# A streaming encoder's experts: contiguous 8 KB weight runs with strided transposes, and tokens' high and low halves in one stationary operand

## The chip, the cores and the metric

The kernel runs on one core of a Trainium2 chip. The metric is the device time of one execution in microseconds (us). The time before is the median of 3 runs.

## The reference, cut to what matters

The reference is one inference step of an encoder layer for 800 tokens: 272 positions of a prompt (256 and 16 meta tokens) and 8 running streams of 16. A projection, a gated convolution, a state-space mixer and an output projection come first. Then each token goes through a two-level mixture of experts: the best of 4 groups, and in it the best 2 of 8 experts, so 2 of 32.

```python
def hier_moe(v, w_coarse, w_fine, w_gate, w_up, w_down):
...
    hg = jnp.einsum('td,edf->tef', t, w_gate)
    hu = jnp.einsum('td,edf->tef', t, w_up)
    act = jax.nn.silu(hg) * hu * gates[:, :, None].astype(t.dtype)
    out = jnp.einsum('tef,efd->td', act, w_down)
```

Here `t` is 800 x 2048 in fp32, `w_gate` and `w_up` are 32 x 2048 x 256, `w_down` is 32 x 256 x 2048: 6 MB of weights for each expert. A final RMSNorm follows.

## The kernel before

The change lies in the stage of the experts. The kernel has routed each token to its two experts and stored the normalised rows in `vbuf`. For each expert `e` of 32, up to `C` = 52 rows are gathered into `xg` by GpSimd, transposed, multiplied by gate and up, put through Silu and product, transposed, multiplied by down, and scattered to `ybuf`. `CM` = 68 is the width of a padded token block.

Precision comes from split operands. Each weight unit of 1 MB (128 partitions x 2048 elements) arrives in one of six slots `mraw`, by a DMA from SP (`mload`, line 482). ACT rounds it to `mH` (`mhi_`, line 778) and DVE writes the rest to `mL` (`mlo_`, line 1643); `mHg`, `mLg` hold four units of gate and up, `mHd`, `mLd` two of down. Tokens are split in the same way: ACT writes `xTH` (`xh`, line 784) and DVE `xTL` (`xl`, line 1648), and for the activations `aTH` (`ah`, line 791) and `aTL` (`al`, line 1653). A product is then three passes: high weight with high and low tokens, low weight with high tokens (`PASSES`). A contraction of 2048 in 16 blocks gives 48 matmuls for gate and up (`gate_up`, line 1123; the gate's 256 columns and the up's 256 side by side in PSUM bank 0), and 24 for down (`down`, line 1145, four banks). A slot goes back to SP when `mlo` counts its unit.

Each engine runs its own list in order, and semaphores couple them. For each expert the order is:

- PE: transposes of `act_` of `e-1` (`at_`, line 1133), `gate_up(e)`, four batches of four transposes of the tokens of `e+1` (`xt_`, line 1111; two PSUM banks, so the third batch waits for the first `xl`), `down(e-1)`.
- ACT: `ah(e-1)`, two `mHd`, copy of the output `yo` of `e-2` (`y_out`, line 797), two `mHg` of `e+1` (after the first half of `gate_up(e)`), Silu of `e` (line 803), `xh(e+1)`, two more `mHg`.
- DVE: `al(e-1)`, two `mLd`, two `mLg`, the product `act_` of `e` (`am`, line 1661), `xl(e+1)`, two more `mLg`.
- GpSimd: gather of `e+1`, scatter of `e-2`. SP: the six weight units.

A unit of gate or up holds contraction rows k x 128 + p on partition p, so each run in memory is one row of 256 columns, 1 KB. A unit of down holds half of the columns of both row blocks, in runs of 4 KB.

Of the kernel before, what the change touches and what calls it, by code (L numbers as in the profile page):

```python
# [32 lines left out]
P = 128  # L33
# [15 lines left out]
def build(nc, ins, outs):  # L49
# [32 lines left out]
    with ctx:  # L82
# [38 lines left out]
        def at(name, off, shape, dt=F32):  # L121
            n = 4
            for s in shape[1:]:
# [89 lines left out]
        aTH = at("aTH", a_r + 2048, [P, 2, CM], F32R)  # L213
        aTL = at("aTL", a_r + 2048 + 1024, [P, 2, CM], F32R)
        slots = at("slots", a_k, [P, NE, 2], U32)
        idg = at("idg", a_k + 512, [P, 2], U32)
# [115 lines left out]
        xg_tr = sem("xg_tr")  # L332
        xh_done, xl_done = sem("xh_done"), sem("xl_done")
        silu_done, am_done, a_tr, ah_done, al_done = (sem("silu_done"), sem("am_done"), sem("a_tr"),
                                                      sem("ah_done"), sem("al_done"))
# [51 lines left out]
        w_o_v = w_o[0].rearrange("(k p) n -> p k n", p=P)  # L387
        w_gate_v = w_gate[0].rearrange("e (k p) n -> e p k n", p=P)
        w_up_v = w_up[0].rearrange("e (k p) n -> e p k n", p=P)
        w_down_v = w_down[0].rearrange("e (k p) n -> e p k n", p=P)  # L390
# [26 lines left out]
        def _(sp):  # L417
# [53 lines left out]

            def mload(n, src, k):
# [9 lines left out]
                sp.dma_start(mraw[s].rearrange("p (k c) -> p k c", k=k), src).then_inc(m_in[s], 16)  # L482

            def load_gu(n, e, half):
                mload(n, w_gate_v[e][:, half * UK:(half + 1) * UK, :], UK)
                mload(n + 1, w_up_v[e][:, half * UK:(half + 1) * UK, :], UK)
# [29 lines left out]
            with sp.If(over > 0):  # L516
                for x in range(8):
                    sp.wait_ge(sc_out[x], 16)
                sp.dma_start(oslots[0:C, :, :], tab.rearrange("(s i) v -> s i v", i=NITEM)).then_inc(osl_in, 16)
                for ps in range(1, MORE):  # L520
                    with sp.Fori(0, NE) as e:
                        n = e + (ps - 1) * NE
                        sp.wait_ge(o_ye, n + 1)
                        sp.dma_start(ogu[:, 0], w_gate_v[e]).then_inc(o_w, 16)
                        sp.dma_start(ogu[:, 1], w_up_v[e]).then_inc(o_w, 16)
                        sp.dma_start(odn[:, :, :], w_down_v[e]).then_inc(o_w, 16)
                sp.wait_ge(o_y, 16 * (MORE - 1) * NE)
# [25 lines left out]
        def _(act):  # L553
# [226 lines left out]
            def xh(e):  # L780

                for b in range(4):
                    act.wait_ge(xg_tr, e * 4 + b + 1)
                    act.activation(xTH[:, 4 * b:4 * b + 4, 0:C],
                                   PS[:, 2 + b % 2, 0:4 * CM].rearrange("p (k c) -> p k c", k=4)[:, :, 0:C],
                                   ACT.Copy).then_inc(xh_done, 1)
# [93 lines left out]
        def _(pe):  # L880
# [221 lines left out]
            MG, MD = (mHg, mLg), (mHd, mLd)  # L1102
            XT, AT = (xTH, xTL), (aTH, aTL)

            def xt_(e):

                pe.wait_ge(xg_in, e * 16 + 16)
                for b in range(4):
                    ge(pe, xl_done, 4 * e + b - 1)
                    for k in range(4):  # L1110
                        ins = pe.transpose(PS[:, 2 + b % 2, k * CM:(k + 1) * CM],
                                           xg[0:CM, (4 * b + k) * P:(4 * b + k + 1) * P], ident[0:CM, 0:CM])
                    ins.then_inc(xg_tr, 1)

            def gate_up(e, n0):

                pe.wait_ge(xl_done, e * 4 + 4)
                ge(pe, am_done, e)
                for half in range(2):
                    pe.wait_ge(mlo, n0 + 2 * half + 2)  # L1120
                    for k in range(UK):
                        for w, a in PASSES:
                            ins = pe.matmul(PS[0:CM, 0, 0:2 * DE], XT[a][:, half * UK + k, :],  # L1123
                                            MG[w][:, 2 * half:2 * half + 2, k * DE:(k + 1) * DE],
                                            start=half == 0 and k == 0 and (w, a) == (0, 0),
                                            stop=half == 1 and k == UK - 1 and (w, a) == PASSES[-1])
                    ins.then_inc(gu_full if half else gu_half, 1)
# [9 lines left out]
            def down(e, n0):  # L1137
                pe.wait_ge(al_done, e + 1)
                ge(pe, yo_done, e)
                pe.wait_ge(mlo, n0 + 2)  # L1140
                for c in range(4):
                    for k in range(2):
                        for w, a in PASSES:
                            o = k * (D // 2) + (c % 2) * 512
                            ins = pe.matmul(PS[0:CM, 4 + c, :], AT[a][:, k, :], MD[w][:, c // 2, o:o + 512],  # L1145
                                            start=k == 0 and (w, a) == (0, 0), stop=k == 1 and (w, a) == PASSES[-1])
# [24 lines left out]
            with pe.If(over > 0):  # L1171
                with pe.Fori(0, (MORE - 1) * NE) as n:
                    pe.wait_ge(o_x, n * 16 + 16)
                    for k in range(KD):
                        ins = pe.transpose(PS[:, 2 + k // 4, (k % 4) * CM:(k % 4 + 1) * CM],
                                           xg[0:CM, k * P:(k + 1) * P], ident[0:CM, 0:CM])
                    ins.then_inc(o_tr, 1)
# [23 lines left out]
        def _(dve):  # L1201
# [443 lines left out]
            def xl(e):  # L1645
                for b in range(4):
                    dve.wait_ge(xh_done, e * 4 + b + 1)
                    TT(xTL[:, 4 * b:4 * b + 4, 0:C], PS[:, 2 + b % 2, 0:4 * CM].rearrange("p (k c) -> p k c", k=4)[:, :, 0:C],
                       xTH[:, 4 * b:4 * b + 4, 0:C].bitcast(F32), ALU.subtract).then_inc(xl_done, 1)
# [12 lines left out]

# [4 lines left out]
            def body(e, first, last):  # L1667
# [59 lines left out]
        def _(pool):  # L1727
# [75 lines left out]
            pool.wait_ge(htr, ND2)  # L1803
            for x in (xTH, xTL, aTH, aTL):
                pool.memset(x[:, :, C:].bitcast(F32), 0.0).then_inc(pad_done, 1)
            pool.memset(act_[:, :], 0.0).then_inc(pad_done, 1)
# [99 lines left out]
```

## Time and profile before

| | |
|---|---|
| time, median of 3 runs | 1904.63 us (1904.34 to 1913.32) |
| profiled execution | span 1909.7 us, no time beside its span is given |
| busy: PE, DVE, ACT, GpSimd | 85%, 60%, 42%, 34% of the span |
| weights and other loads by SP's queue | 324.52 MB, 54.5% of the span of the 16 DMA engines |

The span is that of one execution recorded by the profiler. A row of PE (matmul) or PEld (load of a stationary operand) has a start and a modelled end, and consecutive matmuls overlap in it; the distance from start to start is what counts. PEclk is the granted clock of TensorE as a share of 2.4 GHz. In rows with an arrow, what stands behind it is what ended the wait.

### The profile page before, as it was taken

The numbers are of one execution on the slowest core, as the hardware profiler recorded it, in microseconds if no ns is written. First come the engines' busy times: TensorE is split into PE (matmuls) and PEld (weight loads), VectorE is DVE, ScalarE is ACT, GpSimd is POOL, SyncE is SP. The second block draws the span as 40 slices with busy tenths as digits, with TensorE's granted clock in tenths as the row PEclk, the third lists the DMA queues.
The fourth block names the chain that finished last, engine by engine and source line by source line (L and its number), as shares of the span: only waits on it lengthen the run. The fifth ranks groups of instructions, "written<-read, shape, count | busy, mean of one in ns | idle before, by whom it ended". The sixth has DMA issues, their size and how long they took to land.

```text
span 1909.7 us, 23968 instructions
## 1 busy us (share of the span) xinstructions
PE 1622.7 (85%) x8404; PEld 1341.0 (70%) x8404; DVE 1144.6 (60%) x1402; ACT 806.0 (42%) x757; POOL 653.4 (34%) x931
## 2 busy tenths in 40 slices
PE   1989898797898899999999992899999999999920
PEld 1888887696887799999999992555555555555510
DVE  3661766866855764333242226577777777777726
ACT  3313222222222223222232234577777777766722
POOL 1007989987978700400001112122222222122102
PEclk9998988897987999999999996899999999999965
DMA  7432322222322334843442336699999999999835
GB/s 138 106 111 68 100 78 87 85 74 67 110 68 86 91 111 129 174 132 110 128 136 89 110 110 209 221 340 344 350 344 341 350 337 342 333 347 334 295 104 132
DMA packets 282535, 344.58 MB, mean 180 GB/s; under 512 B 27192, under 2 KB 262200, under 8 KB 278644
## 3 DMA queue, kind: packets, MB, share of 16 engines
q1 hardware_dynamic: 269848, 324.52, 54.5%
q0 software_dynamic: 7344, 17.34, 3.4%
q10 hardware_dynamic: 5272, 1.84, 0.4%
q8 instruction: 36, 0.59, 0.1%
q14 instruction: 35, 0.29, 0.1%
HBM read 337.28 MB, written 20.54 MB: 187 GB/s over the span
## 4 chain that ended last, share of the span: by engine, by line
PE 49%; DVE 19%; issue 11%; DMA 9%; ACT 8%; POOL 3%; SPq 0%; DVEq 0%; POOLq 0%; ACTq 0%
PE PS L928 31%; PE PS L1145 8%; DVE spL L1209 3%; ACT mHg L778 3%; DVE mLg L1643 3%; PE PS L1123 3%; DMA mraw_b<-w_up 2%; PE PS L947 2%; DVE work L1234 2%; DVE st L1235 2%; ACT yo L797 2%; DMA yk<-ybuf 2%; DVE work L1233 2%; ACT mHd L778 1%; DVE work L1231 1%
## 5 line engine op out<-in xcount | busy, mean ns | idle before, releaser
L928 PE MATMUL PS<-uHL,spH 128*128 128x400 f32 x2560 | 687.7, 351 | 15.6 <-DVE spL L1209 13.0
L928 PEld LDWEIGHTS PS<-uHL,spH 128*128 128x128 f32 x2560 | 482.5, 192 | 27.2 <-issue 13.6
L1209 DVE TENSOR_TENSOR spL<-raw,spH 128x2048 fp32r<-128x2048 f32 x100 | 232.5, 2325 | 359.2 <-ACT spH L571 358.5
L928 PE MATMUL PS<-uHL,spL 128*128 128x400 f32 x1280 | 447.7, 350 | 0.0
L571 ACT ACTIVATE spH<-raw 128x2048 fp32r<-128x2048 f32 x100 | 191.3, 1913 | 488.3 <-PE PS L928 466.6
L928 PEld LDWEIGHTS PS<-uHL,spL 128*128 128x128 f32 x1280 | 246.4, 192 | 0.1
L1123 PE MATMUL PS<-mHg,xTH 128*68 128x512 f32 x512 | 203.2, 397 | 1.8 <-issue 0.9
L1123 PE MATMUL PS<-mHg,xTL 128*68 128x512 f32 x512 | 202.0, 395 | 0.0
L1123 PE MATMUL PS<-mLg,xTH 128*68 128x512 f32 x512 | 201.4, 393 | 0.0
L1643 DVE TENSOR_TENSOR mLg<-mraw_a,mHg 128x2048 fp32r<-128x2048 f32 x65 | 146.0, 2289 | 44.8 <-ACT mHg L778 44.8
L1643 DVE TENSOR_TENSOR mLg<-mraw_b,mHg 128x2048 fp32r<-128x2048 f32 x63 | 141.9, 2289 | 36.4 <-ACT mHg L778 36.4
L1818 POOL DMA_INDIRECT ybuf<-yo,ids x32 | 30.1, 940 | 334.9 <-ACT yo L797 291.3
L928 PE MATMUL PS<-tHL,spH 128*128 128x400 f32 x512 | 137.7, 351 | 4.3 <-DVE spL L1209 4.3
L1800 POOL TENSOR_TENSOR xt<-htok,g2b 100x1024 f32<-100x1024 f32 x8 | 19.1, 2385 | 332.3 <-DVE htok L1523 332.3
L1747 POOL TENSOR_TENSOR st<-st,work 128x200 f32<-128x200 f32 (+2 forms) x168 | 127.6, 760 | 13.2
L1746 POOL TENSOR_TENSOR st<-st,work 128x200 f32<-128x200 f32 (+2 forms) x168 | 117.5, 700 | 13.2
L778 ACT ACTIVATE mHg<-mraw_b 128x2048 fp32r<-128x2048 f32 x63 | 117.6, 1906 | 10.2 <-PE PS L1123 8.1
L778 ACT ACTIVATE mHg<-mraw_a 128x2048 fp32r<-128x2048 f32 x65 | 120.5, 1905 | 0.0
L1145 PE MATMUL PS<-mHd,aTH 128*68 128x512 f32 x256 | 105.7, 413 | 6.8 <-DVE mLd L1643 6.8
L1123 PEld LDWEIGHTS PS<-mLg,xTH 128*68 128x68 f32 x512 | 70.9, 138 | 47.9 <-issue 0.6
L1145 PE MATMUL PS<-mHd,aTL 128*68 128x512 f32 x256 | 104.4, 408 | 0.0
L1123 PEld LDWEIGHTS PS<-mHg,xTH 128*68 128x68 f32 x512 | 71.2, 139 | 47.3 <-issue 1.7
(290 smaller groups left out, 2380.3 us busy)
## 6 DMA issues: line engine op xcount, KB each, us to landing
raw<-w_in SPq DMA_DIRECT2D x64, 1024.0 KB, 5.9
mraw_a<-w_gate SPq DMA_DIRECT2D x33, 1024.0 KB, 10.1
mraw_b<-w_down SPq DMA_DIRECT2D x33, 1024.0 KB, 11.2
mraw_a<-w_up SPq DMA_DIRECT2D x32, 1024.0 KB, 11.3
mraw_b<-w_up SPq DMA_DIRECT2D x32, 1024.0 KB, 13.1
mraw_b<-w_gate SPq DMA_DIRECT2D x31, 1024.0 KB, 12.3
mraw_a<-w_down SPq DMA_DIRECT2D x31, 1024.0 KB, 10.8
raw<-w_o SPq DMA_DIRECT2D x16, 1024.0 KB, 5.4
```

The lines of the kernel that those rows point to most:

```text
L571: act.activation(spH[:, s, :], raw[:, s, :], ACT.Copy).then_inc(hi_done, 1)
L778: act.activation(mH[s], mraw[r], ACT.Copy).then_inc(mhi, 1)
L797: act.activation(yo[0:C, :].rearrange("p (n c) -> p n c", n=4), PS[0:C, 4:8, :], ACT.Copy).then_inc(yo_done, 1)
L928: ins = pe.matmul(PS[:, b + m, 0:T], PT[w][:, s, k * UW + m * P:k * UW + (m + 1) * P], rhs[:, a, k0 + k, :], start=first and k == 0 and (w ...
L947: pe.matmul(PS[:, B_BU + m % 3, 0:T], btc[32 * s:32 * s + 32, par, c, :], usc[32 * s:32 * s + 32, par, :], start=True, stop=True).then_inc ...
L1123: ins = pe.matmul(PS[0:CM, 0, 0:2 * DE], XT[a][:, half * UK + k, :], MG[w][:, 2 * half:2 * half + 2, k * DE:(k + 1) * DE], start=half == 0 ...
L1145: ins = pe.matmul(PS[0:CM, 4 + c, :], AT[a][:, k, :], MD[w][:, c // 2, o:o + 512], start=k == 0 and (w, a) == (0, 0), stop=k == 1 and (w, ...
L1209: dve.tensor_tensor(spL[:, s, :], raw[:, s, :], spH[:, s, :].bitcast(F32), ALU.subtract).then_inc(lo_done, 1)
L1233: cc(TT(w2, prev[:, ::-1], a2, ALU.mult))
L1643: TT(mL[s], mraw[rr], mH[s].bitcast(F32), ALU.subtract).then_inc(mlo, 1)
L1746: k(TT(cur, cur, t1, ALU.add))
L1747: k(TT(cur, cur, t2, ALU.add))
```

## The change

Gate and up weights are read with partition p holding rows p x 16 to p x 16 + 15, so that a unit is one run of 8 KB for each partition; down's units hold one row block with all columns, also 8 KB. The transposes of the tokens take every 16th column to match. `xTH` and `xTL` become one tile `xT` of 128 columns (high half in columns 0 to 63, low half in 64 to 127). A high-weight matmul uses all 128 columns and yields both token halves, in PSUM rows 0 to 63 and 64 to 127; a low-weight matmul uses the first 64 columns. ACT copies the lower rows to `gu` (`low_part`), DVE adds the upper ones (`gate_sum`), and Silu and product read `gu`. `xh(e+1)` and `xl(e+1)` stand ahead of Silu and product. `down` goes over the row blocks outermost and waits for each unit by itself.

```diff
-        xTH = at("xTH", a_k + 1152, [P, KD, CM], F32R)
-        xTL = at("xTL", a_k + 1152 + KD * CM * 4, [P, KD, CM], F32R)
+        XL = 64
+        xT = at("xT", a_k + 1152, [P, KD, P], F32R)
+        gu = at("gu", a_r + 3648, [P, 2 * DE])
...
-        w_gate_v = w_gate[0].rearrange("e (k p) n -> e p k n", p=P)
+        w_gate_v = w_gate[0].rearrange("e (p h k) n -> e h p (k n)", h=2, k=UK)
...
-                for h in range(2):
-                    mload(n + h, w_down_v[e][:, :, h * (D // 2):(h + 1) * (D // 2)], 2)
+                for k in range(2):
+                    mload(n + k, w_down_v[e][:, k, :])
...
-            def silu(e):
+            def low_part(e):
                 act.wait_ge(gu_full, e + 1)
                 ge(act, am_done, e)
-                act.activation(sg[0:C, :], PS[0:C, 0, 0:DE], ACT.Silu).then_inc(silu_done, 1)
+                act.activation(gu[0:C, :], PS[XL:XL + C, 0, 0:2 * DE], ACT.Copy).then_inc(cp_done, 1)
+
+            def silu(e):
+                act.wait_ge(gs_done, e + 1)
+                act.activation(sg[0:C, :], gu[0:C, 0:DE], ACT.Silu).then_inc(silu_done, 1)
...
+                low_part(e)
+                if not last:
+                    xh(e + 1)
                 silu(e)
                 if not last:
-                    xh(e + 1)
                     for h in range(2):
                         mhi_(n0 + 2 + h, e, 2 + h, None)
...
                         ins = pe.transpose(PS[:, 2 + b % 2, k * CM:(k + 1) * CM],
-                                           xg[0:CM, (4 * b + k) * P:(4 * b + k + 1) * P], ident[0:CM, 0:CM])
+                                           xg[0:CM, :].rearrange("c (p k) -> c k p", k=KD)[:, 4 * b + k, :],
+                                           ident[0:CM, 0:CM])
...
                 pe.wait_ge(xl_done, e * 4 + 4)
-                ge(pe, am_done, e)
+                ge(pe, gs_done, e)
...
-                        for w, a in PASSES:
-                            ins = pe.matmul(PS[0:CM, 0, 0:2 * DE], XT[a][:, half * UK + k, :],
+                        for w, m in ((0, P), (1, XL)):
+                            ins = pe.matmul(PS[0:m, 0, 0:2 * DE], xT[:, half * UK + k, 0:m],
                                             MG[w][:, 2 * half:2 * half + 2, k * DE:(k + 1) * DE],
...
-                pe.wait_ge(mlo, n0 + 2)
-                for c in range(4):
-                    for k in range(2):
+                for k in range(2):
+                    pe.wait_ge(mlo, n0 + 1 + k)
+                    for c in range(4):
...
+            def gate_sum(e):
+                dve.wait_ge(cp_done, e + 1)
+                TT(gu[0:C, :], PS[0:C, 0, 0:2 * DE], gu[0:C, :], ALU.add).then_inc(gs_done, 1)
...
-                TT(act_[0:C, :], PS[0:C, 0, DE:2 * DE], sg[0:C, :], ALU.mult).then_inc(am_done, 1)
+                TT(act_[0:C, :], gu[0:C, DE:2 * DE], sg[0:C, :], ALU.mult).then_inc(am_done, 1)
...
+                gate_sum(e)
+                if not last:
+                    xl(e + 1)
                 am(e)
                 if not last:
-                    xl(e + 1)
                     for h in range(2):
                         mlo_(6 + h, e, 2 + h)
```

## Rows read from the trace of the kernel before

**Rows 1.** Windows: from:to length, busy PE PEld DVE ACT POOL, PEclk, DMA, GB/s.

```profile
1300.00:1400.00 100.00, 94.10 (x470) 58.45 (x469) 80.17 (x62) 75.85 (x68) 22.26 (x21) 1.00 1.03 348
```

**Rows 2.** Chain that ended last, one expert: start us, us, what.

```profile
1271.14 0.38 DVE act__98 L1661
...
1272.60 5.54 PE PS L1145 x24
1278.14 0.14 PE PS L1133 x2
...
1288.06 1.76 DVE mLg L1643
```

**Rows 3.** Timeline of the next expert, ACT, then DVE, then PE: start us, us.

```profile
1289.36 0.38 ACT L803 ACTIVATE sg<-PS 52x256 f32<-52x256 f32 x1 [1.73 <-PE PS L1123]
...
1280.48 2.29 DVE L1643 TENSOR_TENSOR mLd<-mraw_a,mHd 128x2048 fp32r<-128x2048 f32 x1 [1.00 <-ACT mHd L778]
...
1285.86 4.50 DVE L1643 TENSOR_TENSOR mLg<-mraw_b,mHg 128x2048 fp32r<-128x2048 f32 x2 [0.88 <-ACT mHg L778]
1290.27 0.41 DVE L1661 TENSOR_TENSOR act__98<-PS,sg 52x256 f32<-52x256 f32 x1
...
1291.01 0.75 PE L1111 MATMUL PS<-ident,xg 68*128 68x68 f32 x8 [1.19 <-DVE xTL L1648]
```

**Rows 4.** Line 1661, all 32 products: idle before them, until what.

```profile
  ACT sg L803: 4.9, 1
```

**Rows 5.** Waits, 1200 to 1750 us: in total, times, longest.

```profile
ACT mHd L778 <- DMA mraw_b<-w_down: 1.4, 2, 0.8
ACT mHg L778 <- DMA mraw_b<-w_up: 1.3, 2, 0.9
```

**Rows 6.** Groups by line, 1200 to 1750 us: busy us, mean ns.

```profile
L1643 DVE TENSOR_TENSOR mLg<-mraw_b,mHg 128x2048 fp32r<-128x2048 f32 x56 | 126.0, 2289 | 33.4 <-ACT mHg L778 33.4
...
L797 ACT ACTIVATE yo<-PS 52x2048 f32<-52x2048 f32 x27 | 50.2, 1859 | 0.0
...
L1661 DVE TENSOR_TENSOR act__98<-PS,sg 52x256 f32<-52x256 f32 x28 | 11.5, 409 | 0.0
```

**Rows 7.** Windows around a wait of PE, then three pieces of the chain.

```profile
1227.40:1230.70 3.30, 0.01 (x1) 0.00 (x0) 3.30 (x5) 0.40 (x2) 0.00 (x0) 0.92 1.02 393
1230.70:1236.90 6.20, 6.17 (x21) 3.82 (x22) 3.79 (x5) 4.29 (x4) 1.20 (x2) 0.50 1.07 362
...
1230.72 1.17 PE PS L1111 x8
1231.89 7.92 PE PS L1145 x24
...
1757.29 8.07 PE PS L1145 x24
```

**Rows 8.** Chain: first product, last but one, and the last expert.

```profile
1212.88 0.41 DVE act__98 L1661
...
1796.69 0.37 DVE act__98 L1661
...
1803.80 11.08 PE PS L1123 x48
...
1827.27 7.41 PE PS L1145 x24
```

**Rows 9.** Groups of PE and its loads, then a timeline of line 893.

```profile
L1123 PE MATMUL PS<-mHg,xTL 128*68 128x512 f32 x512 | 202.0, 395 | 0.0
...
L928 PEld LDWEIGHTS PS<-uHL,spH 128*128 128x128 f32 x2560 | 482.5, 192 | 27.2 <-issue 13.6 <-DVE spL L1209 11.3 <-DVE uHL L1285 1.8
...
L1111 PEld LDWEIGHTS PS<-ident,xg 68*128 68x128 f32 x512 | 42.2, 148 | 74.3 <-DVE xTL L1648 46.1 <-DMA xg<-vbuf,idg 22.3
...
L947 PEld LDWEIGHTS PS<-usc,btc 32*128 32x128 f32 x128 | 27.6, 297 | 34.8 <-issue 18.5 <-ACT st L595 13.3 <-ACT usc L583 2.7
...
728.46 0.82 PE L893 MATMUL PS<-ident,fin 128*32 128x128 f32 x6
```

More of the change, by code:

```diff
@@ L387, in build @@
         w_o_v = w_o[0].rearrange("(k p) n -> p k n", p=P)
-        w_gate_v = w_gate[0].rearrange("e (k p) n -> e p k n", p=P)
-        w_up_v = w_up[0].rearrange("e (k p) n -> e p k n", p=P)
+        w_gate_v = w_gate[0].rearrange("e (p h k) n -> e h p (k n)", h=2, k=UK)
+        w_up_v = w_up[0].rearrange("e (p h k) n -> e h p (k n)", h=2, k=UK)
         w_down_v = w_down[0].rearrange("e (k p) n -> e p k n", p=P)
@@ L470, in _, with mload @@
             cursor = [0]
-            def mload(n, src, k):
+            def mload(n, src):
                 s = cursor[0] % MRAW
@@ L481, in mload @@
                 ge(sp, mlo, n - MRAW + 1)
-                sp.dma_start(mraw[s].rearrange("p (k c) -> p k c", k=k), src).then_inc(m_in[s], 16)
+                sp.dma_start(mraw[s], src).then_inc(m_in[s], 16)
             def load_gu(n, e, half):
-                mload(n, w_gate_v[e][:, half * UK:(half + 1) * UK, :], UK)
-                mload(n + 1, w_up_v[e][:, half * UK:(half + 1) * UK, :], UK)
+                mload(n, w_gate_v[e][half])
+                mload(n + 1, w_up_v[e][half])
             def load_d(n, e):
-                for h in range(2):
-                    mload(n + h, w_down_v[e][:, :, h * (D // 2):(h + 1) * (D // 2)], 2)
+                for k in range(2):
+                    mload(n + k, w_down_v[e][:, k, :])
             sp.wait_ge(ml_done, 4)
@@ L523, in _ @@
                         sp.wait_ge(o_ye, n + 1)
-                        sp.dma_start(ogu[:, 0], w_gate_v[e]).then_inc(o_w, 16)
-                        sp.dma_start(ogu[:, 1], w_up_v[e]).then_inc(o_w, 16)
+                        sp.dma_start(ogu[:, 0].rearrange("p (h k) n -> p h (k n)", h=2),
+                                     w_gate_v[e].rearrange("h p m -> p h m")).then_inc(o_w, 16)
+                        sp.dma_start(ogu[:, 1].rearrange("p (h k) n -> p h (k n)", h=2),
+                                     w_up_v[e].rearrange("h p m -> p h m")).then_inc(o_w, 16)
                         sp.dma_start(odn[:, :, :], w_down_v[e]).then_inc(o_w, 16)
@@ L1102, in _ @@
             MG, MD = (mHg, mLg), (mHd, mLd)
-            XT, AT = (xTH, xTL), (aTH, aTL)
+            AT = (aTH, aTL)
             def xt_(e):
@@ L1121, in gate_up @@
                     for k in range(UK):
-                        for w, a in PASSES:
-                            ins = pe.matmul(PS[0:CM, 0, 0:2 * DE], XT[a][:, half * UK + k, :],
+                        for w, m in ((0, P), (1, XL)):
+                            ins = pe.matmul(PS[0:m, 0, 0:2 * DE], xT[:, half * UK + k, 0:m],
                                             MG[w][:, 2 * half:2 * half + 2, k * DE:(k + 1) * DE],
-                                            start=half == 0 and k == 0 and (w, a) == (0, 0),
-                                            stop=half == 1 and k == UK - 1 and (w, a) == PASSES[-1])
+                                            start=half == 0 and k == 0 and w == 0,
+                                            stop=half == 1 and k == UK - 1, skip_group_check=True)
                     ins.then_inc(gu_full if half else gu_half, 1)
@@ L1139, in down @@
                 ge(pe, yo_done, e)
-                pe.wait_ge(mlo, n0 + 2)
-                for c in range(4):
-                    for k in range(2):
+                for k in range(2):
+                    pe.wait_ge(mlo, n0 + 1 + k)
+                    for c in range(4):
                         for w, a in PASSES:
-                            o = k * (D // 2) + (c % 2) * 512
-                            ins = pe.matmul(PS[0:CM, 4 + c, :], AT[a][:, k, :], MD[w][:, c // 2, o:o + 512],
+                            ins = pe.matmul(PS[0:CM, 4 + c, :], AT[a][:, k, :], MD[w][:, k, c * 512:(c + 1) * 512],
                                             start=k == 0 and (w, a) == (0, 0), stop=k == 1 and (w, a) == PASSES[-1])
@@ L1647, in xl @@
                     dve.wait_ge(xh_done, e * 4 + b + 1)
-                    TT(xTL[:, 4 * b:4 * b + 4, 0:C], PS[:, 2 + b % 2, 0:4 * CM].rearrange("p (k c) -> p k c", k=4)[:, :, 0:C],
-                       xTH[:, 4 * b:4 * b + 4, 0:C].bitcast(F32), ALU.subtract).then_inc(xl_done, 1)
+                    TT(xT[:, 4 * b:4 * b + 4, XL:XL + C],
+                       PS[:, 2 + b % 2, 0:4 * CM].rearrange("p (k c) -> p k c", k=4)[:, :, 0:C],
+                       xT[:, 4 * b:4 * b + 4, 0:C].bitcast(F32), ALU.subtract).then_inc(xl_done, 1)
             def al(e):
@@ L1803, in _ @@
             pool.wait_ge(htr, ND2)
-            for x in (xTH, xTL, aTH, aTL):
-                pool.memset(x[:, :, C:].bitcast(F32), 0.0).then_inc(pad_done, 1)
+            for x in (xT[:, :, C:XL], xT[:, :, XL + C:], aTH[:, :, C:], aTL[:, :, C:]):
+                pool.memset(x.bitcast(F32), 0.0).then_inc(pad_done, 1)
             pool.memset(act_[:, :], 0.0).then_inc(pad_done, 1)
```

8 lines of the change are left out of this document (6 added, 2 removed).

## The prediction

> **What bounds the kernel now.** I read the slices of the page first, then the windows of the stage of the experts, then the chain and the timeline inside one expert, then the waits. From about 1200 us on the kernel does one expert after another at an even pace. In a window of 100 us of that stage PE is busy 94% at a granted clock of 1.00 (2.4 GHz), and the DMA engines show a share of 1.03 [rows 1]. Both look like bounds, and the change eases both: gate and up go from 48 matmuls to 32, and the weights come in longer runs. So the question is whether either sets the pace.
>
> The chain says no. One turn of the loop, from one `act_` product on DVE to the next, is 1271.14 to 1290.27, 19.13 us (19.16 in most turns) [rows 2, 3]. It is made of four pieces: 1.46 us for the product, the first `xl` and the last eight transposes of the next expert's tokens; 5.54 us for the 24 matmuls of `down`; 7.72 us from the transposes of `act_` over `ah`, both `mHd`, `yo` and the first `mHg` on ACT; 4.41 us for the two `mLg` on DVE that stand ahead of the product [rows 2, 3]. These pieces fill the turn, and `gate_up` is in none of them: PE does it beside ACT's and DVE's pieces. It is nearly critical. In the timeline ACT sits idle 1.73 us before its Silu, waiting for `gate_up`, and the Silu ends at 1289.74; but the product starts at 1290.27, when DVE has done its second `mLg` [rows 3]. In the whole stage the product waited for the Silu once in 32 times, and that was the last expert [rows 4]. So some 0.5 us separate the two paths, and it is the one without `gate_up` that decides. The transfers decide still less: in 550 us ACT waited for `w_down` 1.4 us and for `w_up` 1.3 us [rows 5].
>
> **The change part by part.** *Gate and up.* 48 matmuls take 11.08 us [rows 8], 0.231 us each; 32 take 7.39 us. The 3.69 us do not shorten the turn, since `gate_up` is not in its path; they turn into idle time of PE. What is late next is the second half of `xt_`: its third batch waits for `xl` of the first batch, which DVE does behind the two `mLg` and now behind `gate_sum`. Today PE sits idle 1.19 us there [rows 3]. With `gate_up` ending 3.69 us earlier and `xl` no earlier, that becomes about 1.2 + 3.7 + 0.3 = 5.2 us in every turn, 6 us and more between matmuls with the transposes on either side.
>
> *The low half and the sum.* ACT's copy of 52x512: 0.38 us for 256 elements [rows 3] and 1.86 us for 2048 [rows 6] give 0.83 ns an element, so 0.59 us. It runs right after the second `mHg`, some 2 us before DVE is done with its `mLg`, and `gate_up` has ended by then, so that time hides it; uncovered it would cost its 0.59 us a turn. Behind it on ACT stand `xh` and the Silu; the first two `xh` still end before DVE is free. `gate_sum` on DVE: 0.41 us for 256 elements and 2.29 us for 2048 [rows 6] give 1.05 ns an element, so 0.68 us, and it takes the product's place in the path: +0.27 us a turn. The product itself moves behind the four `xl` and the Silu behind the four `xh`. Who waits for them is the transpose of `act_`, which PE reaches only after `down` (5.54 us), and the second pair of `mHg` and `mLg`, which start some 0.4 us later; DVE's idle 1.00 us before `mLd` [rows 3] covers that, and nothing is charged.
>
> *Weights.* As many transfers of the same size on SP's queue, with 8 KB where there was 1 KB or 4 KB in a run. ACT waits for them as good as never [rows 5], so a gain is worth at most those 2.7 us, and I take nothing; if they landed later instead, the cover is the time for which each waits in its slot. `down` in the new order has the same 24 matmuls, and its first half needs only one `mLd`: that matters in the last expert alone.
>
> *Strided transposes.* The stationary operand is now read with 64 bytes from column to column. No row has a strided load. From below: nothing, since the load of the same 128 columns takes 148 ns [rows 9]. From above: the slowest load of 128 columns, 297 ns [rows 9]; for the eight transposes in the path (the other eight lie in PE's idle time) 8 x 0.149 = 1.2 us. The operand is nearest to the first row, so I take 0.2 us. The Trainium skill (SBUF — State Buffer, Specifications) says that SBUF has lines of 16 bytes and that each access that crosses to a new line pays a penalty; every column is then another line, with no figure given. No run here shows it; by that rule the upper end would hold, 1.0 us a turn more, and the sum below would come to some 2012 us.
>
> *The clock.* This is the largest term. From 1227.40 us on PE waited 3.3 us at that same place; by the end of the wait the clock was down (mean 0.92), and it stood at 0.50 (1.2 GHz) for the next 6.2 us though PE was busy [rows 7]. The eight transposes then took 1.17 us in place of some 0.75, and `down` 7.92 us in place of 5.54 [rows 2, 7]. At 1757.29 `down` took 8.07 us after a like wait, and the last `down`, after a long one, 7.41 us [rows 7, 8]. I found no stretch of over 3 us without work for PE in this trace after which it was not at 0.50. A gap of 5.2 us in every turn should therefore bring the clock down in every turn, just ahead of the two pieces of PE that are in the path: 0.42 us for the transposes, and for `down` the mean of the three, 7.80 - 5.54 = 2.26 us. From below, with the clock soon back, half of it: 1.1 us; from above 8.07, so 2.53 us. `gate_up` runs when the clock is up again, and were it slow, it has the 5 us.
>
> **The sum.** A turn gains 0.27 + 0.20 + 0.42 + 2.26 = 3.15 us on 19.16. There are 30 turns from the first product to the one before the last, 1212.88 to 1796.69, that is 583.8 us, of which 30 x 19.16 = 574.8 are the even turns [rows 8]; the other 9.0 are the starting turn and the few with a slow clock, which the new price replaces. So +94.5 - 9.0 = +85.5. Outside the turns `gate_up` is in the path: in the last expert 3.69 us less; in the first half of expert 0 eight matmuls, 1.85 us, less; and the last `down` starts after one `mLd` in place of two (two of DVE's take 4.50 us [rows 3]): 2.25 us less. Together -7.8. That leaves +77.7 us. The profiled execution's span is 1909.7 us, 5 us above the median of the runs shown; I put the difference on the median: 1904.6 + 77.7 = 1982 us.
>
> **The rivals.** *Slower as above* (chance 0.75). With the bounds, a turn gains 0.27 + 0 + 0.42 + 1.1 = 1.8 us to 0.27 + 1.0 + 0.42 + 2.53 = 4.2 us: 1941 to 2014 us.
>
> *Alternating operands fill the gap* (0.13). A matmul with 128 columns follows one with 64 all through `gate_up`. If the loads no longer hide, a pair could cost up to its load and its whole length one after the other: 192 ns, the load of 128 columns, plus 395 ns [rows 9]: 32 x 0.587 = 18.8 us. If `gate_up` comes to between 11 and 12.3 us, the gap is today's, the clock holds, and the turn gains only 0.27 us, or 0.47 with the strided loads: 1904.6 + 8 to 14 - 2 (the last `down`) = 1911 to 1917 us. Beyond 12.3 us it enters the path, at 18.8 us 6.5 us a turn, 2110 us. Against it: six transposes whose operands go between 32 and 128 columns took 0.82 us together, at most 0.14 us each [rows 9], against 0.09 us for each of the eight of one width [rows 3]: little room for a pause. The Trainium skill (TensorEngine Tiling (Array Packing), Tiling Modes) states that a change of the tiling mode drains TensorE. If 64 columns count as another mode, that is this rival's cause, and some 0.12 us for each of the 32 would give its 1911 to 1917 us. No run here shows it so far.
>
> *The clock holds* (0.03). Then the turn gains 0.47 us and 1904.6 + 14 - 8 = 1911 us. The rows of the wait at 1227 us speak against it.
>
> *Faster: PE's own work or the DMA engines set the pace* (0.09). The 94% and the share of 1.03 speak for it. A turn would then shrink until DVE, busy 80.2 us in 100 [rows 1], 15.4 us a turn, is full with its 0.68 us more: 16.1 us at best, 1904.6 - 92 - 8 = 1805 us; half of that, 1855 us, is likelier. It decides from the point at which the product waits for the Silu or the transfers rather than for `mLg`; the margin is 0.5 us, but the one wait in 32 speaks against it.
>
> The measurement can tell about 0.5%, 9.5 us, from no change. Faster 0.09, the same 0.10 (the clock holds, and half of the second rival), slower 0.81 (the forecast and the other half). The range takes in the lower rivals and most of the likeliest: 1905 to 2014 us; the likeliest alone 1941 to 2014.
>
> **What would show it.** In the profile after: PE idle about 5 us before the second eight transposes of each expert, with `xTL` as releaser; a granted clock well below 1.00 over the stage, 0.50 during most of `down`; `down` near 7.8 us, 32 matmuls of `gate_up` in 7.4 us; a turn of 22.3 us; ACT's copy 0.59 and DVE's sum 0.68 us; the DMA share below 1. I am wrong if the turn is under 19 us, if the clock stays at 1.00, or if `gate_up` takes over 10 us.

## The result, and the profile after

The kernel after takes 1973.78 us in the median of 4 runs (1972.77 to 1976.59), the kernel before 1907.91 us beside it on the same chip (4 runs, 1904.34 to 1913.32). The ratio is 1.0336, 95% interval 1.0312 to 1.0361: 66 us slower. The forecast was 1982 us, 1905 to 2014. The profiled execution of after took 1972.77 us with a span of 1971.0.

The page first: two rows of its slices, the granted clock and the share of the DMA engines, each in 40 parts of the span.

```profile
PEclk9998898798898999999999976788878888888875
DMA  7332322222232336543343336888888888889734
```

The stage of the experts fills the slices from the 25th on. The clock reads 7 or 8 tenths in nearly all of them, and the DMA share 8. A window of that stage and four pieces of one turn show both (columns as in [rows 1]; the third column from the right is the granted clock).

```profile
1300.00:1400.00 100.00, 81.17 (x349) 53.93 (x348) 72.72 (x60) 69.53 (x65) 19.00 (x18) 0.84 0.85 305
...
1402.25:1405.25 3.00, 1.00 (x9) 0.86 (x7) 2.78 (x2) 2.95 (x5) 2.54 (x2) 0.90 1.02 410
1405.25:1407.89 2.64, 0.00 (x0) 0.00 (x0) 2.64 (x4) 0.20 (x1) 0.00 (x0) 0.50 0.97 335
1407.89:1411.40 3.51, 3.51 (x14) 2.35 (x15) 1.32 (x4) 2.64 (x4) 1.19 (x2) 0.50 1.00 378
1411.40:1415.90 4.50, 4.50 (x22) 2.79 (x21) 4.33 (x2) 1.95 (x2) 0.00 (x0) 0.99 0.53 173
```

PE was busy 94% at a clock of 1.00 before [rows 1] and is busy 81% at 0.84 now. In the turn, 1.00 us of transposes is followed by 4.64 us of nothing; the clock is at 0.50 by the middle of that, and stays there through the next 3.5 us of work. The timeline of the same turn says what PE waits for (the counterpart of [rows 3]).

```profile
1402.25 1.00 PE L1123 MATMUL PS<-ident,xg 68*128 68x68 f32 x8
...
1404.26 0.59 ACT L809 ACTIVATE gu<-PS 52x512 f32<-52x512 f32 x1
...
1406.88 0.68 DVE L1672 TENSOR_TENSOR gu<-PS,gu 52x512 f32<-52x512 f32 x1
...
1407.89 1.17 PE L1123 MATMUL PS<-ident,xg 68*128 68x68 f32 x8 [4.64 <-DVE xT L1661]
```

The copy is done at 1404.85, two microseconds before DVE comes to the sum. The second eight transposes wait for the first `xl`, which follows that sum. The chain runs on from there; two turns of it (the counterpart of [rows 2]):

```profile
1406.88 0.68 DVE gu L1672
1407.56 0.29 DVE xT L1661
...
1407.89 1.17 PE PS L1123 x8
1409.06 6.72 PE PS L1157 x24
...
1421.66 1.81 ACT mHg L784
...
1427.90 0.68 DVE gu L1672
...
1428.92 1.17 PE PS L1123 x8
1430.09 8.03 PE PS L1157 x24
```

The ring is the one of before, with `gate_sum` in the product's place and a slower `down`: 6.72, 8.03 and, in a third kind of turn, 7.18 us, where it was 5.54 [rows 2]. The 32 products make 31 turns; the 28 in the middle, the third to the thirtieth, take 21.62 us on the mean. Before they took 19.16 mostly, and 19.45 on the mean with some longer ones among them. `gate_up` has 32 matmuls in 7.42 us and is in no turn of the chain. The waits of the stage, 1250 to 1750 us (total, times, longest), name the same place and no wait of ACT for weights:

```profile
PE PS L1123 <- DVE xT L1661: 108.2, 23, 4.8
```

### The profile page after: what moved, and what is told of

Same layout as the page of the kernel before. It is cut to its first block, busy times and chain, and to the rows that moved or that the text cites. A ratio compares the mean times of both kernels' runs of the same rounds, so it can differ in the third digit from the quotient of the medians.

```text
span 1971.0 us, 23037 instructions
## 1 busy us (share of the span) xinstructions
PE 1580.6 (80%) x7892; PEld 1345.4 (68%) x7892; DVE 1170.7 (59%) x1434; ACT 826.5 (42%) x789; POOL 654.0 (33%) x931
## 4 chain that ended last, share of the span: by engine, by line
PE 50%; DVE 16%; issue 14%; ACT 9%; DMA 5%; POOL 3%; SPq 1%; ACTq 0%; DVEq 0%; POOLq 0%
PE PS L940 31%; PE PS L1157 11%; DVE spL L1222 3%; ACT mHg L784 3%; ACT mHd L784 3%; PE PS L959 2%; PE PS L1123 2%; DVE work L1247 2%; DVE st L1248 2%; ACT yo L803 2%; DVE work L1246 1%; DMA yk<-ybuf 1%; DMA raw<-w_in 1%; DVE work L1244 1%; DMA raw<-w_ssm_out 1%
## 5 line engine op out<-in xcount | busy, mean ns | idle before, releaser
L1136 PE MATMUL PS<-mHg,xT 128*128 128x512 f32 x512 | 207.7, 406 | 0.9 <-issue 0.9
L1136 PE MATMUL PS<-mLg,xT 128*64 128x512 f32 x512 | 204.7, 400 | 0.0
L1123 PE MATMUL PS<-ident,xg 68*128 68x68 f32 x512 | 69.5, 297 | 168.2 <-DVE xT L1661 144.5
L1123 PEld LDWEIGHTS PS<-ident,xg 68*128 68x128 f32 x512 | 64.5, 205 | 177.2 <-DVE xT L1661 149.0
L1136 PEld LDWEIGHTS PS<-mHg,xT 128*128 128x128 f32 x512 | 98.4, 192 | 48.7 <-issue 3.7
L1157 PE MATMUL PS<-mHd,aTH 128*68 128x512 f32 x256 | 126.5, 494 | 5.7 <-ACT yo L803 5.7
L1767 POOL TENSOR_TENSOR st<-st,work 128x200 f32<-128x200 f32 (+2 forms) x168 | 125.6, 748 | 13.2
L1157 PE MATMUL PS<-mHd,aTL 128*68 128x512 f32 x256 | 122.6, 479 | 0.0
L1157 PE MATMUL PS<-mLd,aTH 128*68 128x512 f32 x256 | 121.0, 473 | 0.0
```

The source lines that it names most:

```text
L1123: ins = pe.transpose(PS[:, 2 + b % 2, k * CM:(k + 1) * CM], xg[0:CM, :].rearrange("c (p k) -> c k p", k=KD)[:, 4 * b + k, :], ident[0:CM, ...
L1136: ins = pe.matmul(PS[0:m, 0, 0:2 * DE], xT[:, half * UK + k, 0:m], MG[w][:, 2 * half:2 * half + 2, k * DE:(k + 1) * DE], start=half == 0 a ...
L1767: k(TT(cur, cur, t2, ALU.add))
```

## The experiments

| kernel | median us | ratio to before, 95% | mean turn us | clock, DMA share at 1300 to 1400 us |
|---|---|---|---|---|
| before | 1906.71 to 1911.27 | | 19.45 | 1.00, 1.03 |
| after | 1973.78 | 1.0312 to 1.0361 | 21.62 | 0.84, 0.85 |
| e1: after, PE's gap filled | 1921.64 | 1.0031 to 1.0070 | 19.80 | 1.00, 0.91 |
| e2: weights' part alone | 1942.37 | 1.0110 to 1.0166 | 20.52 | 0.95, 0.90 |
| e3: merged operand alone | 1970.08 | 1.0271 to 1.0315 | 21.59 | 0.85, 0.98 |
| e4: after, lists reordered | 1876.53 | 0.9783 to 0.9825 | 18.24 | 0.97, 0.95 |
| e5: strided transposes alone | 1939.60 | 1.0138 to 1.0175 | 20.45 | 0.95, 1.02 |
| e6: long runs alone | 1904.87 | 0.9970 to 0.9997 | 19.17 | 1.00, 0.94 |
| e7: e4 with short runs | 1908.79 | 0.9982 to 1.0022 | 19.42 | 0.95, 1.05 |
| e8: before, lists reordered | 1910.46 | 0.9991 to 1.0039 | 19.45 | 0.98, 1.04 |
| e9: after, second order | 1852.93 | 0.9684 to 0.9733 | 17.66 | 0.91, 0.99 |
| e10: e8 with the weights' part | 1900.63 | 0.9959 to 0.9985 | 19.09 | 1.00, 0.93 |
| e11: e9, gap filled | 1847.03 | 0.9668 to 0.9714 | 17.60 | 0.98, 0.99 |

Each ratio is to runs of the kernel before beside it on the same chip, and the first row has their medians. The mean turn is that of the 28 turns in the middle, from product to product, in the profiled execution.

**e1, the gap of PE filled.** Is it the idle time and its clock, or the new work?

```diff
                 for b in range(4):
+                    if b == 2 and not isinstance(e, int):
+                        pe.wait_ge(al_done, e - 1)
+                        pe.wait_ge(mlo, 6 * e - 2)
+                        for x in range(18):
+                            pe.matmul(PS[0:CM, 1, :], aTH[:, 0, :], mHd[:, 0, 0:512], start=True, stop=True)
```

> The kernel after, with 18 matmuls of down's shape (512 columns, result not used) put into PE's idle time ahead of the third batch of token transposes, in 28 of the 30 turns; nothing else is changed. In the trace after, that idle time is 4.64 us, and `gate_up` takes 7.42 us for 32 matmuls, 0.23 us each, so 18 of them take 4.2 us and just fit. Theory (the loss is TensorE's clock, which falls to 0.50 because of that idle time): the clock stays at 1.00, `down` goes back to 5.5 us, and a turn is that of before plus what stays of the new work in the path, 19.16 + 0.27 (sum in place of the product) + 0.25 (last eight transposes, 1.00 us in place of 0.75) = 19.7 us in place of 21.6: 1974 - 28 x 1.9 = 1920 us, 1910 to 1932. Rival 1 (the new work itself, copy, sum and strided loads, makes the loss): 1965 us or more, with the clock restored. Rival 2 (the clock falls for another reason): 18 matmuls at half the clock take 8.3 us in a gap of 4.6, and the time rises above 1974, up to 2080 us.

Measured: 1921.64 us, 52 us less than after with more work. One turn in its windows (from the first eight transposes to `down`, then `down`), and the second eight in its timeline:

```profile
1428.10:1435.03 6.93, 6.27 (x36) 4.31 (x36) 5.68 (x6) 3.69 (x6) 2.73 (x2) 1.00 0.96 350
1435.03:1440.60 5.57, 5.57 (x28) 3.37 (x26) 4.11 (x5) 4.26 (x4) 1.29 (x2) 1.00 0.83 344
```

```profile
1433.92 1.11 PE L1128 MATMUL PS<-ident,xg 68*128 68x68 f32 x8 [0.66 <-DVE xT L1666]
```

The clock stays at 1.00 and `down` takes 5.6 us. The turn of 19.80 us is 19.16 + 0.27 for the sum + 0.36 for the eight strided transposes (1.11 in place of 0.75). Rival 1 falls: the new work costs 0.63 us a turn, the idle time and what it does to the clock the other 1.8. Rival 2 falls too, since the time went down.

**e2 and e3, each half alone.** e2 puts the 8 KB runs, the strided transposes and the new order of `down` into the kernel before; e3 takes them out of the kernel after. The core of e2's diff against before (e3's is its reverse, against after):

```diff
-        w_gate_v = w_gate[0].rearrange("e (k p) n -> e p k n", p=P)
+        w_gate_v = w_gate[0].rearrange("e (p h k) n -> e h p (k n)", h=2, k=UK)
...
-                                           xg[0:CM, (4 * b + k) * P:(4 * b + k + 1) * P], ident[0:CM, 0:CM])
+                                           xg[0:CM, :].rearrange("c (p k) -> c k p", k=KD)[:, 4 * b + k, :],
+                                           ident[0:CM, 0:CM])
```

> The kernel before with the weights' part of the change alone: runs of 8 KB, strided transposes, `down` over the row blocks outermost; 48 matmuls in gate and up, no copy and no sum. Theory: `gate_up` keeps its 11.1 us, PE has no new idle time, the clock stays at 1.00, and only the last eight transposes grow, from 0.75 to 1.00 us: 30 x 0.25 = 7.5 us more, about 2 us less in the last `down`: 1905 to 1916 us. Rival (the weights' part carries the loss of 66 us): 1960 us or more. Rival (longer runs relieve the transfers, and these set part of the pace): below 1900 us.

> The kernel after with the weights' part undone: runs of 1 KB and 4 KB, transposes of adjacent columns, one wait ahead of `down`; 32 matmuls in gate and up with the copy and the sum. Theory: the idle time of PE comes from the 32 matmuls, so the clock falls as in the kernel after and the time is nearly the same, 1966 to 1980 us, the last eight transposes still at 1.17 us. The DMA share, 1.03 at a turn of 19.16 us before, would be about 0.9. Rival (strided loads or the order of the runs make a good part of the loss): 1910 to 1945 us.

e3 came as expected: 1970.08 us. The merged operand alone makes nearly the whole loss. Only the DMA share did not come down with the longer turn: 0.98, where about 0.9 had been expected. Its transposes, of adjacent columns, in the timeline:

```profile
1420.17 0.66 PE L1121 MATMUL PS<-ident,xg 68*128 68x68 f32 x8
...
1425.83 1.17 PE L1121 MATMUL PS<-ident,xg 68*128 68x68 f32 x8 [5.00 <-DVE xT L1658]
```

At the low clock eight of them take 1.17 us, as the strided ones do in the kernel after; at the full clock 0.66 against 1.00.

e2 missed: 1942.37 us, some 30 us above the expectation, with all of `gate_up` in place. Its timeline and windows in one turn:

```profile
1422.90 0.99 PE L1113 MATMUL PS<-ident,xg 68*128 68x68 f32 x8
1424.74 1.11 PE L1113 MATMUL PS<-ident,xg 68*128 68x68 f32 x8 [0.86 <-DVE xTL L1651]
```

```profile
1422.90:1425.85 2.95, 2.09 (x18) 1.94 (x17) 2.10 (x5) 1.41 (x4) 0.00 (x0) 1.00 1.02 375
1425.85:1429.25 3.40, 3.40 (x10) 1.78 (x8) 1.90 (x3) 3.36 (x3) 1.20 (x2) 0.52 0.99 417
```

PE idles only 0.86 us, less than before's 1.19 [rows 3], and yet the clock is down (mean 0.52) from early in `down` on, which then takes 7.1 us. That happens in 18 of the 28 turns in the middle; turns with it take 21.1 us, those without 19.5. So a second thing lowers the clock, and it is in the weights' part.

**e5 and e6, the weights' part split.** e5 has only the strided line of the diff above in the kernel before, e6 the rest of e2.

> The kernel before with the strided transposes alone: the 16 transposes of an expert's tokens take every 16th column; the weights keep their runs of 1 KB and 4 KB and their order of rows, so that tokens and weights no longer match in the contraction and the output is another one. The kernel with the weights' part alone came to 1942 us, 31 us above before, where 1905 to 1916 had been expected: in two of three of its turns the clock fell to 0.50 early in `down`, which then took 6.9 to 7.1 us in place of 5.6. Theory S (the strided transposes do it: between the last matmul of gate and up and `down` PE has 0.99 + 0.86 + 1.11 us of strided transposes and idle time there, where before it is 0.66 + 1.19 + 0.75): the same falls here, 1932 to 1952 us. Rival (the 8 KB runs, or `down` over the row blocks outermost, do it): no falls, 30 x 0.36 us for the last eight transposes at most, 1908 to 1922 us.

> The other half of the weights' part alone: the kernel before with 8 KB runs and `down` over the row blocks outermost, and transposes of adjacent columns as before; tokens and weights no longer match in the contraction, so the output is another one. Theory S (the strided transposes lower the clock): the clock is that of before, 0.97 to 1.00 in the stage, a turn takes 19.16 us or a little less, and about 2 us less go into the last `down`: 1896 to 1912 us; no turn waits for a transfer, before or here, so the longer runs give nothing. Rival (runs or `down`'s order do it): 1930 us or more.

e5 takes 1939.60 us with the turns of e2, e6 1904.87 with every middle turn between 19.14 and 19.20 us. The strided transposes do it, not the runs. The timeline of e6 beside that of e2:

```profile
1427.72 0.66 PE L1113 MATMUL PS<-ident,xg 68*128 68x68 f32 x8
1429.56 0.75 PE L1113 MATMUL PS<-ident,xg 68*128 68x68 f32 x8 [1.17 <-DVE xTL L1649]
```

Here the transposes are short, the idle time is longer, and the clock holds. From the end of `gate_up` to `down` PE has 2.6 us of transposes and idle time in e6, 2.95 in e2 and e5. Long runs do have an effect: the turns of 20 to 22 us that the kernel before shows now and then are gone, and the mean turn is 0.28 us shorter, 8 us over the stage. In that execution the first product came 5.6 us later than before, and between the medians only 3.6 us are left, less than 0.5%. e6 doesn't part the runs from `down`'s new order; what speaks for the runs is the chain of the kernel before, shown with e7 and e8.

**e4, e7 and e8, the order of the lists.** If two `mHg` and two `mLg` in the ring set the pace, they can be moved out of it.

```diff
                 if not (first or second):
                     y_out(e - 2)
                 n0 = 4
-                if not last:
-                    for h in range(2):
-                        mhi_(n0 + h, e, h, (gu_half, e + 1))
                 low_part(e)
...
-                    for h in range(2):
-                        mhi_(n0 + 2 + h, e, 2 + h, None)
+                    for h in range(4):
+                        mhi_(n0 + h, e, h, None)
...
-                if not last:
-                    for h in range(2):
-                        mlo_(4 + h, e, h)
                 gate_sum(e)
...
-                    for h in range(2):
-                        mlo_(6 + h, e, 2 + h)
+                    for h in range(4):
+                        mlo_(4 + h, e, h)
```

> The kernel after with the order of two lists changed: on ACT the first two `mHg`, and on DVE the first two `mLg`, move behind the Silu and the product of the same expert, so that copy, sum and the `xl` follow `mLd` directly. The same work is done. Theory (the turn is a ring of ACT's and DVE's work in which the two `mHg` and `mLg` stand, and `gate_up` stands beside it): with two mLg (4.41 us) out of the ring the shorter `gate_up` counts, the idle time of PE goes, and the turn falls to about 17.6 us, DVE's own 15.4 + 0.68 = 16.1 us a turn being the floor: 1974 - 30 x 4.0 = 1854 us, 1830 to 1900, below the kernel before. Rival 1 (the clock falls all the same, 2.2 us a turn in `down` and the transposes): 1905 to 1930 us. Rival 2 (transfers or the sum of the work set the turn, not the order): 1960 to 1985 us.

> The kernel with the two lists reordered, which came to 1876.5 us with a turn of 18.23 us, with the weights' part undone: runs of 1 KB and 4 KB, transposes of adjacent columns, one wait ahead of `down`. Theory T1 (at that pace the short runs would bind): the DMA share was 1.03 at a turn of 19.16 us with short runs, 0.95 at 18.23 us with long ones; if short runs need some 19 us a turn, the turn is 18.8 to 19.3 us and ACT waits for weights: 1890 to 1910 us. Theory T2 (the transfers still have room; the turn is the ring of `xl`, last eight transposes, `xh`, Silu, four `mLg` and the second half of `gate_up`): the last eight transposes save 0.36 us, the turn is 17.9 us: 1862 to 1878 us. So this tells whether the 8 KB runs are worth anything once the turn is short.

> The kernel before with its lists reordered and nothing of the change: on ACT one `mHg` ahead of the Silu and three behind it in place of two and two, on DVE one `mLg` ahead of the product and three behind it. Theory (two `mLg` in the ring set the turn of 19.16 us, with 0.5 us of room to `gate_up`): the turn falls until the 48 matmuls of `gate_up` decide, about 18.6 us, and the time to 1885 to 1900 us, some 10 us and more above the reordered kernel after, which is what 32 matmuls are worth there. Rival 1 (transfers of 1 KB runs bind at 19 us): 1900 to 1912 us, with waits of ACT for weights. Rival 2 (the list's order doesn't matter): 1905 to 1912 us, without such waits.

e4 takes 1876.53 us, some 2% less than before: the same instructions as after and 97 us less. The turn of 18.24 us is longer than the 17.6 I had worked out, and its ring is another one. From the chain:

```profile
1430.43 3.97 PE PS L1133 x16
...
1436.07 1.13 PE PS L1120 x8
...
1437.46 0.40 ACT sg L813
1437.86 1.82 ACT mHg L784
1439.70 0.05 DVE mLg L1653
...
1446.31 2.30 DVE mLg L1653
...
1448.65 3.98 PE PS L1133 x16
```

Now the first `mHg` behind the Silu, the four `mLg` and the second half of `gate_up` (16 matmuls) stand in it; the first half and `down` do not.

e7, the same with short runs, takes 1908.79 us: theory T1. e8, the kernel before reordered, takes 1910.46: not its theory, but rival 1. Both have turns as short as expected (17.85 and 18.65 us) between others of 20 us, and both show what was as good as absent before [rows 5]: ACT waiting for weights. The waits of e7, 1250 to 1750 us, then a piece of e7's chain:

```profile
ACT mHg L782 <- DMA mraw_a<-w_up: 40.2, 22, 3.1
...
ACT mHd L782 <- DMA mraw_a<-w_down: 23.7, 26, 2.7
```

```profile
1422.67 13.18 DMA mraw_a<-w_down
```

e7, e8 and the kernel before have quite different shortest turns (17.85, 18.65 and 19.13 us), and all three come to a mean turn of 19.4 us and to 344 GB/s from 1250 to 1750 us. So the transfers with short runs come in at some 19.4 us a turn, whatever the engines could do. The kernel before stood beyond that edge already. Its first twenty turns or so went faster than the transfers, which fell behind: the `w_up` units for slots `mraw_b` took 11.5 us from issue to landing in the median at 1230 to 1350 us, and 14.9 at 1600 to 1750. Pieces of its chain after that:

```profile
1596.81 15.87 DMA mraw_b<-w_up
...
1618.36 7.10 PE PS L1145 x24
...
1656.84 15.47 DMA mraw_b<-w_up
...
1678.38 6.66 PE PS L1145 x24
...
1704.29 5.53 PE PS L1123 x24
...
1735.55 15.64 DMA mraw_b<-w_up
```

Three times a transfer sets the turn there. ACT waits no more than 0.9 us for it [rows 5], but each time PE's pause before the second eight transposes, 1.19 us as a rule, grows to between 1.8 and 2.2 us, and a slow `down` follows: 7.10, 6.66 and 8.07 us [rows 7]. A late transfer thus costs more through the clock than through the wait itself.

**e9 and e11, a second order, and its gap filled.** e9 puts one `mHg` ahead of the copy, where ACT was idle 2.08 us a turn in e4, and one `mLg` between `xl` and product. e11 adds 4 matmuls ahead of the third batch, as in e1. e9 against e4 (the two loops over four units behind now start at the second):

```diff
+                if not last:
+                    mhi_(n0, e, 0, (gu_half, e + 1))
                 low_part(e)
...
                     xl(e + 1)
+                    mlo_(4, e, 0)
                 am(e)
```

> The kernel after with its lists in another order than the one that came to 1876.5 us: on ACT one `mHg` stands ahead of the copy (where ACT was idle 2.08 us a turn there), three behind the Silu; on DVE one `mLg` stands between the `xl` and the product, three behind the product. The same work is done. Theory (in that kernel the turn of 18.23 us is the ring of copy, sum, `xl`, last eight transposes, `xh`, Silu, first `mHg`, four `mLg`, second half of `gate_up`; the 1.82 us of the first `mHg` and the 0.4 us of the Silu come out of it, and DVE's own 16.1 us or the transfers are next, 0.945 x 18.23 = 17.2 us a turn by the DMA share): a turn of 16.7 to 17.7 us, 1876 - 30 x (0.5 to 1.5) = 1830 to 1860 us. Rival 1 (the transfers hold at 18.2 us even with long runs): 1872 to 1880 us, with waits of ACT for weights. Rival 2 (the clock falls in more turns): 1880 us or more.

> The kernel with the second order of lists, which came to 1853 us, with 4 matmuls of down's shape (result not used) in the idle time ahead of the third batch of token transposes, in 28 of 30 turns. In its trace that idle time is 37.4 us in 28 turns, 1.3 us each, and 4 matmuls take 0.93. The turn is 16.73 us at its shortest and 17.66 in the mean; the granted clock is 0.94, `down` takes 7.08 us in some turns and 5.6 in others, and the DMA share is 0.98. Theory (the falls of the clock make the longer turns): the clock goes to 0.98 or more and the turn to 16.8 to 17.3 us: 1825 to 1843 us. Rival 1 (the transfers make the longer turns, as the share of 0.98 suggests): the clock rises, ACT waits longer for weights, and the time stays at 1846 to 1856 us. Rival 2 (the added matmuls stand in the path, where the idle time is shorter than they are): 1856 to 1870 us.

e9 takes 1852.93 us, as forecast. In e11 the clock rises from 0.94 to 0.98 over 1220 to 1740 us, the mean turn only goes from 17.66 to 17.60, and 1847.03 us lie where its rival 1 put them. A window of e11, then its waits from 1250 to 1750 us and a piece of its chain:

```profile
1220.00:1740.00 520.00, 490.18 (x2310) 325.67 (x2309) 462.56 (x385) 441.35 (x415) 368.75 (x115) 0.98 0.98 379
```

```profile
ACT mHd L784 <- DMA mraw_b<-w_down: 26.4, 17, 3.0
```

```profile
1416.18 12.83 DMA mraw_b<-w_down
```

A transfer of `w_down` stands ten times in the chain of these 500 us. e9 and e11 come to the same mean turn and the same 379 GB/s at different clocks, so with long runs the transfers come in at some 17.6 us a turn, and by this chain they are now the main bound; that nothing else has a share in it is not shown. e11 is the fastest kernel of the study, 3.1% below before.

**e10, 48 matmuls with everything else eased.** e8's lists with long runs and strided transposes.

> The kernel before with the weights' part of the change (8 KB runs, strided transposes, `down` over the row blocks outermost) and its lists reordered, one `mHg` and one `mLg` ahead of the Silu and the product; 48 matmuls, no copy and no sum. With short runs the reordered kernel before came to 1910 us: its undisturbed turns took 18.65 to 18.68 us, the others up to 20.4 us, with `w_down` at the head of the chain. Theory T1 (there the transfers took back the gain; long runs free it, and only the strided transposes cost): a turn of 18.7 to 19.1 us, without waits for weights, 1885 to 1905 us; against this the kernel with 32 matmuls and reordered lists, 1876 us, shows what the merged operand is worth. Theory T2 (the clock falls as in the kernel with strided transposes alone, where PE stood idle 0.86 us between the two eights): 20 us a turn and 1925 us or more, without waits for weights. Rival (the transfers hold it still): 1905 to 1915 us, with waits for weights.

1900.63 us, theory T1: each middle turn takes 19.05 to 19.12 us, and the chain has PE at nearly every step.

```profile
1428.33 11.06 PE PS L1125 x48
...
1441.74 5.52 PE PS L1146 x24
```

The second eight in the timeline:

```profile
1440.63 1.11 PE L1112 MATMUL PS<-ident,xg 68*128 68x68 f32 x8 [0.41 <-DVE xTL L1650]
```

PE idles 0.41 us between the two eights there, and the clock is 1.00 all the time although the transposes are strided. Here `gate_up` is in the ring with all 48 matmuls, as it is in the short turns of e8, and in such a ring 16 fewer would shorten the turn by themselves. e9, which has the whole change and nearly the same order of lists, is 48 us faster than e10 on the same chip.

## Why the prediction was right, and where its terms were off

*The ring.* Right. The turn of after is 21.62 us, and 21.62 - 19.16 = 2.46 = 0.27 (sum for product) + 0.42 (last eight transposes, 1.17 for 0.75) + 1.77 (`down`, 7.31 on the mean for 5.54). `gate_up` lost the 3.66 us that were forecast, and none of it was seen. e4 settles that the order made the ring: it does the same work in 18.24 us. One reading was too strong. In six of the turns of before it is the first half of `gate_up` (24 matmuls, 5.53 us at 1704.29) that stands in the chain where `ah`, both `mHd` and `yo` stand in the others: the two ways to the first `mHg` are nearly equal, so a shorter `gate_up` left the other one as it was.

*The clock.* Right in cause, and shown by e1. The term for `down` was mis-sized: +2.26 had been taken from two turns of before with a `down` of about 8 us and from the last one [rows 7, 8], but the low clock ended earlier in two of three turns, and it measured +1.77. The trace of before had two more slow `down`s, 7.10 and 6.66 us (in the chain beside e7); with them the mean of the five is 7.43 us and the term +1.89. The wait ahead of the 8.07 us was no "like wait" either: 1.98 us, where the first was 3.3.

```profile
1756.12 1.17 PE L1111 MATMUL PS<-ident,xg 68*128 68x68 f32 x8 [1.98 <-DVE xTL L1648]
```

*The idle time.* 4.64 us in the turn above, against 5.2.

*Copy and sum.* 0.59 and 0.68 us, as worked out, and the copy was hidden.

*Strided transposes.* The step priced them by the time that their loads take, 0.2 us in the path. In the kernel after it is nothing, since at the low clock eight take 1.17 us either way; at the full clock it is 0.36 (e1). What the step missed is that the longer transposes lower the clock even where `gate_up` has all its 48 matmuls: e5 lost 31 us, not the 6 that 0.2 us a turn make. In the kernel after this was covered, since the gap had lowered the clock already; 31 us of the one part (e2) and 59 of the other (e3) came to 66 together. The Trainium skill (SBUF — State Buffer, Specifications (TRN2)) has each access that crosses to a new 16-byte line pay a penalty. At the full clock the trace agrees, in kind: eight take 1.00 us for 0.66 and 1.11 for 0.75, some 0.35 us more, where the upper end had 1.2.

*Weights.* The step gave the runs nothing in the kernel after, and e3 bears that out: without them it takes 1970.08 us. But [rows 5] was read too far. ACT's own waits are small, yet the transfers set the late turns of before, and 0.28 us a turn are theirs (e6). With the lists reordered the long runs are worth 32 us (e4 against e7).

*The sum.* The 30 turns gave 63.3 us where it had +85.5, and the profiled executions lie 61.3 us apart where it had +77.7. The time forecast, 1982 us, is nearer to the 1973.78 measured than that, in part by luck: it stood on 1904.6 us, and the kernel before took 1907.91 beside the kernel after.

*Head and tail.* The sum had -7.8 us, and measured -2.0: the first sum came 0.9 later than the first product had, and the stretch from the last but one sum to the end took 110.1 us, where it was 113.0 from the last but one product. The chain has the causes.

```profile
1187.71 9.17 DMA xg<-vbuf,idg
...
1200.54 6.76 PE PS L1136 x16
...
1869.88 7.42 PE PS L1136 x32
...
1889.54 7.51 DMA ybuf<-yo,ids
...
1897.13 1.88 ACT yo L803
```

At the head the gather took 9.17 us for 7.53, and the first half of the first `gate_up` saved 0.79 us for the 1.85 assumed, since it ran mostly at the low clock (0.55 on the mean). At the end `gate_up` gave its 3.66 us. The transposes and `down` just ahead of it, slow as in every turn, stood in no term and took back 1.6. The last `yo` then waited for the scatter of the expert before, 7.51 us, which a longer path had hidden; `down`'s 2.25 us went there. The slower first gather goes with the runs: it took 7.5 to 8.2 us in the five kernels with short runs and 8.4 to 10.0 in the eight with long ones; by what way is not shown.

*The rivals.* Alternating operands cost nothing: 32 matmuls in 7.42 us, 0.23 each as before [rows 8]. So the drain that the Trainium skill (TensorEngine Tiling (Array Packing), Tiling Modes) states for a change of mode does not show between 128 and 64 columns; whether these count as two modes stays open. The clock did not hold. The rival on the faster side had a share in the truth: transfers did set the late turns of before, but freeing them was worth 4 us in the medians (e6), not the 50 or 100 of that rival.

What stays open is why strided transposes with 0.86 us of idle time between them lower the clock in some turns and spare others: 18 of 28 in e2, 17 in e5 and 10 in e4, where the pause is the same. With 0.41 us in e10 they never did.

## What to carry to other kernels

Cutting work that stands beside the ring of waits only makes idle time, and here idle time on TensorE cost 1.8 us a turn through the clock, where the work itself had cost nothing; find the ring first, and reorder the lists so that the cut work stands in it. Then look for the bound right behind: here long runs were worth 4 us until the order was mended, and 32 us after. A small total of waits for transfers doesn't show that they set nothing: look at the last turns of a long stage, when what was loaded ahead is used up. Price a slower small operation by what it does to the clock of the large one behind it, not by its own time alone.

## What the runs showed of the hardware that was not expected

- The clock fell (mean 0.52 over the next 3.4 us) behind two eights of strided transposes with 0.86 us of idle time between them, in 18 of 28 turns (e2), and in none behind two eights of adjacent columns with 1.17 us between them (e6), though the second pause is the longer one.
- Eight transposes of every 16th column take 1.00 us for 0.66 at the full clock, and 1.17 us for 1.17 at half of it.
- 6 MB of weights an expert and its gather and scatter come in at some 19.4 us with runs of 1 and 4 KB (344 GB/s in e7 and e8) and some 17.6 with 8 KB (379 in e9 and e11). The share of the DMA engines reads 1.05 and 0.99 there (e7, e11), but also 0.98 with the short runs at a turn of 21.59 us (e3), so a share near 1 tells little of how much room is left.
